# Expert stage of a hybrid decoder block: plain fp32 products in two column tiles, 1 MiB weight pieces with 8 KB rows

**Profiler page.** How to read it: one execution, slowest core, us unless ns; L and a number is a source line. 1 busy time by engine, 2 the same in 40 slices (tenths; PEclk the granted TensorE clock), 3 DMA queues, 4 the chain that set the end, 5 groups by cost and what they waited for, 6 DMA issues and landing times.

```text
span 2875.5 us, 35167 instructions
## 1 busy us (share of the span) xinstructions
PE 2642.4 (92%) x11768; PEld 1840.3 (64%) x11768; DVE 1790.4 (62%) x2289; ACT 1441.3 (50%) x1726; POOL 373.5 (13%) x498
## 2 busy tenths in 40 slices
PE   7998889998999989999999599999999999999993
PEld 5646667787778777788785355555555555555551
DVE  3365673135642466634323688888888888888886
ACT  3103333223322333312222388788788788888872
POOL 0030000003320134000000111111111111111120
PEclk9999999999999999999999699999999999999996
DMA  4122212222223222444323599999999999999994
GB/s 163 62 76 92 74 58 68 96 95 81 74 81 96 95 73 79 164 173 165 100 95 133 176 343 353 338 348 355 342 352 352 344 356 343 350 348 346 360 359 190
DMA packets 288436, 585.54 MB, mean 204 GB/s; under 512 B 27504, under 2 KB 29728, under 8 KB 280928
## 3 DMA queue, kind: packets, MB, share of 16 engines
q1 hardware_dynamic: 272976, 529.75, 53.4%
q10 hardware_dynamic: 9312, 34.98, 3.2%
q0 software_dynamic: 6064, 19.67, 2.1%
HBM read 565.94 MB, written 35.68 MB: 209 GB/s over the span
## 4 chain that ended last, share of the span: by engine, by line
PE 83%; DVE 8%; ACT 3%; issue 3%; DMA 2%; POOL 1%; ACTq 0%; DVEq 0%; POOLq 0%; SPq 0%
PE bank L831 38%; PE bank L553 27%; PE bank L574 9%; PE bank L677 2%; PE bank L818 1%; ACT parts L882 1%; DVE parts L1208 1%; DVE mem L1595 1%; PE bank L724 1%; PE bank L663 1%; DMA mem<-x 1%; PE bank L782 1%; PE bank L728 1%; DVE mem L1387 0%; DMA mem<-expert_rows 0%
## 5 line engine op out<-in xcount | busy, mean ns | idle before, releaser
L831 PE MATMUL bank<-parts 128*64 128x512 f32 x4608 | 1096.7, 400 | 3.9 <-DVE parts L1598 3.8
L1584 DVE TENSOR_TENSOR parts<-mem,parts 128x1024 fp32r<-128x1024 f32 x768 | 903.3, 1220 | 152.4 <-ACT parts L1137 146.1
L831 PEld LDWEIGHTS bank<-parts 128*64 128x64 f32 x4608 | 630.0, 137 | 458.9 <-issue 35.6
L553 PE MATMUL bank<-parts 128*128 128x512 f32 x3648 | 866.4, 398 | 20.1 <-ACT mem L1013 6.3
L1137 ACT ACTIVATE parts<-mem 128x1024 fp32r<-128x1024 f32 x768 | 789.1, 1055 | 132.1 <-PE bank L831 123.8
L553 PEld LDWEIGHTS bank<-parts 128*128 128x128 f32 x3648 | 693.2, 191 | 173.4 <-issue 10.4
L1208 DVE TENSOR_TENSOR parts<-mem,parts 128x1024 fp32r<-128x1024 f32 (+1 forms) x208 | 260.4, 1253 | 678.7 <-ACT parts L882 676.9
L882 ACT ACTIVATE parts<-mem 128x1024 fp32r<-128x1024 f32 (+1 forms) x208 | 218.2, 1051 | 826.4 <-PE bank L553 517.2
L574 PE MATMUL bank<-parts 128*128 128x512 f32 x1152 | 263.3, 391 | 3.1 <-DVE parts L1208 3.1
L574 PEld LDWEIGHTS bank<-parts 128*128 128x128 f32 x1152 | 217.2, 189 | 48.7 <-DVE parts L1208 3.5
L487 POOL COPY mem<-mem 64x1 uint32 x32 | 29.4, 919 | 1016.4 <-DVE mem L1606 1016.4
(11 more groups left out here) (232 smaller groups left out, 1707.2 us busy)
## 6 DMA issues: line engine op xcount, KB each, us to landing
mem<-w_gate SPq DMA_DIRECT2D x256, 512.0 KB, 8.2
mem<-w_up SPq DMA_DIRECT2D x256, 512.0 KB, 5.3
mem<-w_down SPq DMA_DIRECT2D x256, 512.0 KB, 7.8
mem<-w_in SPq DMA_DIRECT2D x136, 512.0 KB, 3.3
mem<-w_o SPq DMA_DIRECT2D x32, 512.0 KB, 3.6
gates<-mem ACTq DMA_DIRECT2D x10, 1024.0 KB, 3.9
mem<-gates ACTq DMA_DIRECT2D x10, 1024.0 KB, 6.9
mem<-x ACTq DMA_DIRECT2D x8, 1024.0 KB, 10.4
```

The lines of the kernel that those rows point to most:

```text
L553: last = nc.tensor.matmul(banks[bank + f][:, :], lhsT=ww[:, kk, f * P:(f + 1) * P], rhs=xx[:, k, :], start=k == 0 and i == 0, stop=k == CK ...
L831: last = nc.tensor.matmul(banks[bank][0:R, :], lhsT=xx[:, k, :], rhs=ww[:, kk, :], start=k == 0 and i == 0, stop=k == ks - 1 and i == len( ...
L1584: V.tensor_tensor(e_low[cc % E_SPLIT_SLOTS], e_ring[cc % E_SLOTS], e_high[cc % E_SPLIT_SLOTS].bitcast(F32), ALU.subtract).then_inc(e_low_r ...
```

**Timings so far.**

| What | Value |
|---|---|
| Time, median of 3 runs (lowest to highest) | 2883.11 us (2882.54 to 2883.87) |
| Span of the profiled execution | 2875.5 us |
| Busy share of the span: TensorE matmul, VectorE, ScalarE, GpSimd | 92%, 62%, 50%, 13% |
| Expert products (line 831) on the chain that ended last | 38% of the span |
| Loads of w_gate, w_up, w_down | 256 each, 512 KB each |
| Memory traffic in the expert stage, by the page's slices | 333 to 360 GB/s |

**Reference program.**

```python
D_MODEL, SEQ, N_EXPERTS, TOPK_EXP, D_EXPERT = 2048, 512, 32, 2, 512
...
eid = (grp[:, None] * EXP_PER_GROUP + e_idx).reshape(-1)
order = jnp.argsort(eid)
tok = order // TOPK_EXP
xs = t[tok]
sizes = jnp.bincount(eid, length=N_EXPERTS).astype(jnp.int32)
a = lax.ragged_dot(xs, w_gate, sizes)
u = lax.ragged_dot(xs, w_up, sizes)
y = lax.ragged_dot(jax.nn.silu(a) * u, w_down, sizes)
y = y * gate.reshape(-1)[order][:, None].astype(y.dtype)
return jax.ops.segment_sum(y, tok, num_segments=n).reshape(b, s, d)
```

**Patch.** The expert stage drops the high and low parts. TensorE multiplies the loaded fp32 weights themselves, in pairs: one product writes partitions 0 to 63 of a PSUM bank, the other partitions 64 to 127. The gate product is paired with the up product, and two column blocks of the down product are paired with each other. The weights come in 12 pieces of 1 MiB, with 8 KB contiguous in memory for each partition, and 12 slots hold one whole expert; the slots that held the fp32r parts are used. A slot is loaded again when TensorE is done with its step. Because a partition now holds four consecutive rows of weights, the transposes take every fourth column of the tokens. The result tile has 128 partitions of 1024 columns, so that it is evicted by two instructions and scattered as half rows.

```diff
-E_SLOTS = 12
-E_SPLIT_SLOTS = 6
-AHEAD = 5
-E_CHUNKS = 2 * KD // CK + D_EXP // P // CK * (D // 512)
+E_CK = 4
+E_CHUNK = E_CK * D_EXP
+E_IN = 2 * KD // E_CK
+E_CHUNKS = E_IN + D_EXP // P
+E_STEPS = E_IN // 2 + D_EXP // P
 PANEL_GATE = 4 * 512
...
     h2_d = nc.dram_tensor("h2_rows", (T, D), F32, kind="Internal").ap()
-    y2_d = nc.dram_tensor("expert_rows", (2 * T, D), F32, kind="Internal").ap()
-    slots_d = nc.dram_tensor("slot_rows", ((TILES + 1) * R, 2), U32, kind="Internal").ap()
+    y2_d = nc.dram_tensor("expert_rows", (4 * T, D // 2), F32, kind="Internal").ap()
+    slots_d = nc.dram_tensor("slot_rows", ((TILES + 1) * R, 4), U32, kind="Internal").ap()
...
-        act_e, act_h = at(U + 10240, 512)[0:R], act_all[0:R]
-        actT = [part(2 * D, 4, R), part(2 * D + 512, 4, R)]
-        e_ring = [at(a, CK, 512) for a in [RING + s * CHUNK for s in range(SLOTS)] +
-                  [U + a for a in (12288, 13312, 2048, 3072, 6144, 7168, 8192, 9216)]]
-        e_parts = 2 * D + 1024
-        e_high = [part(e_parts + 2 * s * CHUNK, CK, 512) for s in range(E_SPLIT_SLOTS)]
-        e_low = [part(e_parts + (2 * s + 1) * CHUNK, CK, 512) for s in range(E_SPLIT_SLOTS)]
-        assert e_parts + 2 * E_SPLIT_SLOTS * CHUNK <= TOTAL_PARTS
+        xg_all = at(U, D)
+        xg = xg_all[0:R]
+        xgT = at(U + 2048, KD, R)
+        yb = at(U + 3072, D // 2)
+        act_e, act_all = at(U + 4096, 512), at(U + 4608, 512)
+        act_h, actT = act_all[0:R], at(U + 5120, 4, R)
+        e_ring = [mem[:, RING + s * E_CHUNK:RING + (s + 1) * E_CHUNK] for s in range(2)] + \
+            [streamed[:, s * E_CHUNK:(s + 1) * E_CHUNK] for s in range(E_CHUNKS - 2)]
+        assert 2 * E_CHUNK <= SLOTS * CHUNK and (E_CHUNKS - 2) * E_CHUNK <= TOTAL_PARTS
         yfin = [at(a, 2, D) for a in (RING, U, U + 2 * D, U + 4 * D)]
 
...
                 for c in range(E_CHUNKS):
-                    s = c % E_SLOTS
-                    if isinstance(tile, int) and tile == 0 and c < E_SLOTS:
+                    step = c // 2 if c < E_IN else c - E_IN // 2
+                    if isinstance(tile, int) and tile == 0:
                         for r, v in ROOM[c]:
                             sp.wait_ge(r, v)
                     else:
-                        sp.wait_ge(e_low_ready, tile * E_CHUNKS + (c - E_SLOTS + 1))
-                    if c < 16:
-                        w = w_gate if c < 8 else w_up
-                        src = w[bass.ds(expert, 1), c % 8 * CK * P:(c % 8 + 1) * CK * P, :]
+                        sp.wait_ge(e_done, tile * E_STEPS + (step + 1 - E_STEPS))
+                    if c < E_IN:
+                        w, rows = (w_gate, w_up)[c % 2], c // 2 * E_CK * P
+                        src = w[bass.ds(expert, 1), rows:rows + E_CK * P, :]
+                        src = src.rearrange("e (p k) n -> p (e k n)", p=P)
                     else:
-                        cb, half = (c - 16) // 2, c % 2
-                        src = w_down[bass.ds(expert, 1), half * CK * P:(half + 1) * CK * P, cb * 512:(cb + 1) * 512]
-                    sp.dma_start(e_ring[s], src.rearrange("e (k p) n -> p (e k) n", p=P)).then_inc(e_loaded[s], 16)
-                    if isinstance(tile, int) and c == E_SLOTS - 1:
-                        sp.wait_ge(slots_written, 16 * 2 * NT)
-                        sp.dma_start(table_u[0:R], slots_d.rearrange("(n p) c -> p n c", p=R)) \
+                        src = w_down[bass.ds(expert, 1), :, :].rearrange("e (p k) n -> p k (e n)", p=P)[:, c - E_IN, :]
+                    sp.dma_start(e_ring[c], src).then_inc(e_loaded[c], 16)
+                if isinstance(tile, int) and tile == 0:
+                    sp.wait_ge(slots_written, 16 * 2 * NT)
+                    by_tile = slots_d.rearrange("(n p) c -> p n c", p=R)
+                    for half in range(2):
+                        sp.dma_start(table_u[half * R:half * R + R], by_tile[:, :, 2 * half:2 * half + 2]) \
                             .then_inc(slots_loaded, 16)
-                        sp.wait_ge(xg_loaded, 16)
-
...
                 indices_ready(tile * 4 + 4)
-                pool.indirect_dma_start(out=y2_d, out_offset=bass.IndirectOffsetOnAxis(ap=scatter_u[0:R], axis=0),
+                pool.indirect_dma_start(out=y2_d, out_offset=bass.IndirectOffsetOnAxis(ap=scatter_u, axis=0),
                                         in_=yb, in_offset=None,
                                         bounds_check=last_result, oob_is_err=False).then_inc(yb_sent, 16)
 
...
@@ -821,39 +823,41 @@
 
                 for kk in range(8):
                     k = 8 * g + kk
-                    last = transpose_r(banks[2 + g], kk, xg_all[:, k * P:(k + 1) * P])
+                    rows = k // E_CK * E_CK * P + k % E_CK
+                    last = transpose_r(banks[2 + g], kk, xg_all[:, rows:rows + (P - 1) * E_CK + 1:E_CK])
                 last.then_inc(xgT_ps, 1)
 
-            def products(bank, x, k, slot, kk, ks):
-
-                both = pairs([e_high[slot], e_low[slot]], x)
-                for i, (ww, xx) in enumerate(both):
-                    last = nc.tensor.matmul(banks[bank][0:R, :], lhsT=xx[:, k, :], rhs=ww[:, kk, :],
-                                            start=k == 0 and i == 0, stop=k == ks - 1 and i == len(both) - 1)
-                return last
+            def pair(bank, x, first, second, k, ks):
+
+                nc.tensor.matmul(banks[bank][0:R, :], lhsT=x[:, k, :], rhs=first, start=k == 0, stop=k == ks - 1)
+                return nc.tensor.matmul(banks[bank][R:2 * R, :], lhsT=x[:, k, :], rhs=second, start=k == 0,
+                                        stop=k == ks - 1)
 
             def expert_tile(tile):
-                for c in range(16):
-                    pe.wait_ge(e_low_ready, tile * E_CHUNKS + (c + 1))
-                    if c in (0, 4):
-                        pe.wait_ge(xgT_low, tile * 2 + (c // 4 + 1))
-                    for kk in range(CK):
-                        last = products(c // 8, xgT, CK * (c % 8) + kk, c % E_SPLIT_SLOTS, kk, KD)
+                pe.wait_ge(xgT_act, tile + 1)
+                pe.wait_ge(xgT_dve, tile + 1)
+                for q in range(E_IN // 2):
+                    pe.wait_ge(e_loaded[2 * q], tile * 16 + 16)
+                    pe.wait_ge(e_loaded[2 * q + 1], tile * 16 + 16)
+                    for j in range(E_CK):
+                        cols = slice(j * D_EXP, (j + 1) * D_EXP)
+                        last = pair(0, xgT, e_ring[2 * q][:, cols], e_ring[2 * q + 1][:, cols], E_CK * q + j, KD)
                     last.then_inc(e_done, 1)
                 pe.wait_ge(xg_loaded, tile * 16 + 32)
-                transpose_rows(tile + 1, 0)
+                for g in range(2):
+                    transpose_rows(tile + 1, g)
 
 
                 pe.wait_ge(act_ready, tile + 1)
                 for f in range(4):
-                    last = transpose_r(banks[0], f, act_all[:, f * P:(f + 1) * P])
+                    last = transpose_r(banks[1], f, act_all[:, f:D_EXP:4])
                 last.then_inc(actT_ps, 1)
-                transpose_rows(tile + 1, 1)
-                pe.wait_ge(actT_low, tile + 1)
...
+                pe.wait_ge(actT_sb, tile + 1)
+                for f in range(4):
+                    w = e_ring[E_IN + f]
+                    pe.wait_ge(e_loaded[E_IN + f], tile * 16 + 16)
+                    for b in range(2):
+                        last = pair(4 + b, actT, w[:, b * 512:b * 512 + 512], w[:, 1024 + b * 512:1536 + b * 512], f, 4)
                     last.then_inc(e_done, 1)
 
...
+            def transposed_rows(tile):
+                act.wait_ge(xgT_ps, tile * 2 + 1)
+                nc.scalar.activation(xgT[:, 0:8, :], banks[2][:, :].rearrange("p (k n) -> p k n", k=8), ACT.Copy) \
+                    .then_inc(xgT_act, 1)
+
+            def expert_tile(tile):
+
+                act.wait_ge(e_done, tile * E_STEPS + E_IN // 2)
+                nc.scalar.activation(act_e[R:2 * R], banks[0][0:R, :], ACT.Silu).then_inc(silu_done, 1)
+                transposed_rows(tile + 1)
                 act.wait_ge(actT_ps, tile + 1)
+                nc.scalar.activation(actT, banks[1][:, 0:4 * R].rearrange("p (k n) -> p k n", k=4), ACT.Copy) \
+                    .then_inc(actT_sb, 1)
...
+            def transposed_rows(tile):
+                dve.wait_ge(xgT_ps, tile * 2 + 2)
+                V.tensor_copy(xgT[:, 8:16, :], banks[3][:, :].rearrange("p (k n) -> p k n", k=8)).then_inc(xgT_dve, 1)
+
+            def expert_tile(tile):
+
                 dve.wait_ge(silu_done, tile + 1)
+                V.tensor_tensor(act_h, banks[0][R:2 * R, :], act_e[R:2 * R], ALU.mult).then_inc(act_ready, 1)
+                transposed_rows(tile + 1)
                 dve.wait_ge(yb_sent, tile * 16 + 16)
+                dve.wait_ge(e_done, tile * E_STEPS + E_STEPS)
+                V.tensor_copy(yb[:, 512:1024], banks[5][:, :]).then_inc(y_dve, 1)
```

(157 more changed lines are left out.)

**Effect.** The edit saved 6.0% of the run time.

The changed kernel takes 2707.26 us (median of 4 runs, 2707.15 to 2712.02), the kernel before 2882.82 us (median of 4, 2879.65 to 2883.87). The ratio is 0.9398, 95% interval 0.9384 to 0.9411. The profiled execution of the changed kernel has a span of 2710.2 us; those of its three other runs are 2705.3 to 2705.4 us.

The account below looks back on a forecast made before the run. With TensorE at 26 us a tile, the DMA alone was to bind at 32.8 us per expert: 1625 + 31 x 32.8 + about 6 = 2648 instead of 2827 us; less a little for the clock, 2708 us, range 2655 to 2860.

Parts of the forecast that it names:

- Two products side by side: Expert stage, TensorE: the halves of a pair overlap, so a tile's 24 pairs take 24 x 0.867 = 20.8 us.
- the case without overlap: Expert stage: a tile takes 46.6 us, the kernel about 3170 us; chance of slower by over 0.2%: 0.20.
- TensorE's time for a tile: Expert stage: 20.8 us of pairs plus 5 us for silu, transposes and the wait between phases, 26 us.
- Two things bind at once: Expert stage before: TensorE busy 291.69 of 300 us, and DMA at share 1.00 with 348 GB/s, both bind.
- the later expectation: Changed kernel with 2 KB rows: 348 GB/s, a tile's loads take 37.6 us instead of 32.1, kernel about 2878 us.
- The rate of large rows: Expert stage loads with 8 KB rows: 400 GB/s over a long stretch, 32.8 us for each expert.
- The ends of the stage: End of the expert stage: about 6 us added after 1625 + 31 x 32.8 us.
- The clock: Expert stage: TensorE's clock may fall while it waits for weights, trimming the gain from 179 to about 175 us.
- 2648: End of the expert stage: 1625 + 31 x 32.8 + about 6 = 2648 us, instead of 2827 us.

**Why the prediction was right, and where it was not.**

**The main cause.** The kernel before was bound by TensorE: its three fp32r products for each block of weights held a tile at 37.7 us. With half of the weight traffic taken away it took 2882.3 us, as before. Plain fp32 products in pairs, one written to partitions 0 to 63 and the other to 64 to 127 (two column tiles), cut TensorE's need for a tile to 25.8 us (measured with half of the loads taken from the changed kernel, 2497.7 us), and what binds then is the loading: 13.1 MB for each tile at 409 to 399 GB/s, 32.3 us. Of the 175.6 us gained, 66.6 come with the 8 KB rows (with 2 KB rows the changed kernel took 2773.9 us). The other 109 are there with 2 KB rows too, and rest on TensorE's relief. What the larger pieces and the ring of a whole expert add to those 109 was not taken apart.

**Two products side by side: right.** The prediction took the cost of a plain fp32 product, 867 ns in two passes, from another stage of the kernel. It assumed that a pair in two column tiles costs as much as one product. Measured: 0.86 us for a pair. With both products of a pair written to the same 64 partitions, the kernel took 3163.6 us; the prediction had put the case without overlap at about 3170 us. The Trainium skill, in "TensorEngine Tiling (Array Packing)", section "Key Properties", says that tiles operate independently and can run weight loads and matmuls in parallel; the trace agrees, with the same pass of both products starting 0.01 us apart.

**TensorE's time for a tile: right.** 20.8 us for pairs and an estimated 5 us around them made 26 us; a tile took 25.8 us in the kernel with half of the loads.

**"Two things bind at once": wrong.** The prediction read the DMA share of 1.00 before as a second limit, and 348 GB/s as what rows of 2 KB can do. Halving the loads of the kernel before left its time at 2882.3 us, so only TensorE bound, and in the changed kernel rows of 2 KB move 371 to 380 GB/s. The trace before already had 387 GB/s from 2020 to 2030 us, with 2 KB rows alone: the prediction compared the best short stretches of long rows with an average over 300 us of short ones. The step did not enter the sum, since the forecast used the rate of large rows and not a ratio to 348. It did spoil the later expectation that 2 KB rows in the changed kernel would give back the whole gain: 2878 us expected, 2773.9 us measured.

**The rate of large rows: right, a little low.** Short stretches of 415 and 426 GB/s in the trace before were discounted to 400. The first was not one of long rows alone: of its 2.90 MB, 0.41 MB were weight pieces with 2 KB rows. The stage held 409 GB/s for 600 us and 399 GB/s in the 300 us after. The Trainium skill, in "DMA: Bandwidth & Descriptors", section "Measured (HBM→SBUF, 128 partitions, SWDGE, issued from GpSimd)", gives 425 GB/s for a 16 MB transfer on one core and 341 GB/s for 1 MB; under "Where 436 GB/s comes from" it also names about 358 GB/s as a limit on HBM's side for each core, which the section before puts down to both cores of a pair streaming. Here, with the loads issued from SyncE and on one core alone, 1 MB pieces queued behind each other held 409 GB/s, above the last of these.

**The ends of the stage: too small.** The prediction gave about 6 us to all that the loads don't cover. In the changed kernel 17.6 us lie between the landing of the last load (2645.0 us) and the last eviction (2662.6 us): the last four pairs, the transposes and all down products. Up to there 31 experts took 1011.2 us from the first product on, against the 1016.8 us that the prediction gave them at 400 GB/s. The term that was 11.6 us too small and the rate that was a little low nearly cancel.

**The clock: present, its price in part open.** The prediction set aside about 4 us for TensorE's clock. The granted clock did fall: it was 0.50 (1.2 GHz) for 5.2 us at the start of the last tile's down products, after the transposes, and it averaged 0.90 to 0.95 over the stage where it was 0.97 before. In that last tile, with no load left to wait for, it cost 2.7 us: the down products took 9.8 us, and 7.1 us in the last tile of the kernel with half of the loads, where the clock stayed at 1.00. Within the stage TensorE mostly waits for the next load anyway: 409 GB/s were held at a granted clock of 0.95 and of 0.91. What it cost there beyond that was not measured.

**How exact the hit is.** 2708 us was predicted and 2707.3 measured, but this owes something to chance. In the profiled execution the stage ended at 2662.6 us where 2648 had been worked out. Of these 14.6 us, 8.8 were there at the first product, and 7.4 of those already at the end of the output projection, which the change does not touch (1553.5 against 1546.1 us). The remaining 5.8 us are the stage itself, 1028.8 against 1022.8 us and rounding. The other runs of the changed kernel had spans 4.9 us shorter, and the profiled execution of the kernel before was a short one: the two profiled spans, 2875.5 and 2710.2 us, lie only 165.3 us apart, where the medians lie 175.6 us apart. So the forecast of 175 us less, worked out from the one trace, met the medians by some 10 us of spread between executions.

**Left open.** Why 2 KB rows are slower is not separated. In the changed kernel with such rows the DMA share is 1.05 at 378 GB/s, where it is 1.01 at 409 GB/s with 8 KB rows, which points to the transfers. But the queue that issues them is occupied there for 569 of the 600 us from 2000 to 2600 us, against 255 us in the changed kernel, and spreading the issue over two queues was not tried. That a queue is occupied proves no limit by itself: in the kernel before it was so for 557 of the same 600 us, with TensorE as the limit. Open too is why the rate falls late in the stage, from 409 to 399 GB/s with 8 KB rows and from 380 to 371 with 2 KB rows.

**What to carry to other kernels.**

Before a high DMA share is read as a limit, halve the bytes and see whether the time moves; a share of 1.00 stood beside a kernel that lost nothing when half of its loads went. Where only 64 columns are stationary, two plain fp32 products written to the two halves of the partitions cost as much as one, which beats three fp32r products (0.43 against 0.71 us for a block of weights) and frees the engines that made the parts. When that makes the loads the limit, the length of the contiguous rows is worth some per cent of the rate (409 against 378 GB/s here). A ring that holds a whole round of weights kept the loads going through the gaps between the phases (a share of 1.01 throughout); what the ring alone is worth was not measured.

**What the runs showed of the hardware that was not expected.**

The DMA share does not measure how near the engines are to their limit: it was 1.00 at 348 GB/s and 0.62 at 181 GB/s for the same 2 KB rows in the kernel before, and 1.05 at 378 GB/s in the changed kernel with such rows.

TensorE's clock can fall during a stretch in which TensorE is busy all the time. Windows of the changed kernel in its last tile: a stretch with waits for loads, the last gate and up products, the transposes, the first and the last down products.

```profile
2638.00:2645.00 7.00, 4.50 (x20) 1.26 (x16) 0.00 (x0) 0.00 (x0) 0.00 (x0) 1.00 0.49 198
2645.00:2648.70 3.70, 3.60 (x17) 1.27 (x17) 0.00 (x0) 0.00 (x0) 0.00 (x0) 1.00 0.13 55
2648.80:2652.30 3.50, 3.50 (x20) 2.74 (x20) 1.38 (x2) 1.18 (x2) 0.00 (x0) 0.87 0.07 30
2652.80:2658.00 5.20, 5.20 (x14) 1.50 (x16) 0.00 (x0) 0.00 (x0) 0.00 (x0) 0.50 0.02 8
2658.60:2662.50 3.90, 3.90 (x20) 1.05 (x16) 0.00 (x0) 0.00 (x0) 0.00 (x0) 1.00 0.02 4
```

The clock is at its full level (2.4 GHz) through the products at 2645, falls to half (1.2 GHz) during the transposes, and the down products then need 0.85 us for a pass instead of 0.43 until it rises again. Waits for loads are not needed for that. In the changed kernel with half of the loads no product waits for one, and the clock still fell after the transposes of the last tile but one. Its windows: the products before the transposes, the transposes, the down products at half clock, and those after them.

```profile
2403.80:2410.80 7.00, 7.00 (x35) 2.19 (x31) 0.00 (x0) 0.00 (x0) 0.00 (x0) 1.00 0.99 337
2410.90:2414.30 3.40, 3.35 (x20) 2.71 (x20) 1.39 (x2) 1.19 (x3) 0.00 (x0) 1.00 1.06 316
2415.90:2418.40 2.50, 2.50 (x8) 0.66 (x7) 0.00 (x0) 0.00 (x0) 0.00 (x0) 0.50 0.07 26
2419.30:2423.30 4.00, 4.00 (x20) 1.29 (x18) 0.00 (x0) 0.00 (x0) 0.00 (x0) 1.00 0.73 242
```

From 2000 to 2450 us it did so nine times, once in two tiles, each time for under 4 us; in the tile after this one it stayed at 1.00 through the same transposes (2437.2 to 2440.6 us) and the passes after them took 0.43 us. In the changed kernel, where TensorE waits for loads, the stretches at half clock are more frequent and up to twice as long, 7 us in the last tile. That the waits make them so is likely and not shown.
